# One buffer for caches and states, more staging views, and a reordered start and end in an eight-core encoder layer

## The edit

- The sample caches arrive in one load to a buffer `cch` of 272 columns, and GpSimd copies them to the history buffers. The states are copied by GpSimd back to `cch` and leave in one store (one for the samples, one for the prompt), where there were eight of each. The sample history buffers move from the gate weight's tile to the second weight's (`wpb`) and to `pT[1]`.
- The last ten weight stages go through ten listed views, where they shared four in turn.
- The output weight's eight casts are done by GpSimd (0 to 3), VectorE (4, 5) and ScalarE (6, 7); before, GpSimd did 0 to 3 and VectorE the rest within units 4 and 5.
- Three pairs of gate casts move to units 5 to 7, the last pair to unit 8, and units 4 to 7 have an order of their own on TensorE, ScalarE and VectorE.
- The xn blocks 6, 7 and 8 are issued ahead of output stages instead of behind them, and the first state store goes behind all weights.
- Beyond unit 35, the transposes of the next block stand between gate and second product, and the last block runs in two halves of 512 columns: gate and second product, tanh, multiply and add (on VectorE, where the other blocks' add is on GpSimd), square, final and store.

The core of the diff, in its order: buffers and views, TensorE, ScalarE, VectorE, GpSimd, SyncE.

```diff
 
-        SUV = wgb[:, 5:8, :].bitcast(F32).rearrange("p k n -> p (k n)")
-        US = [SUV[:, c * 136:(c + 1) * 136].rearrange("p (s t) -> p s t", s=4) for c in range(4)]
-        VS = [SUV[:, 544 + g * 192:544 + (g + 1) * 192].rearrange("p (s t) -> p s t", s=4) for g in range(4)]
+        SUV = wpb[:, :, :].bitcast(F32).rearrange("p k n -> p (k n)")
+        SU3 = pT[1][:, :, :].bitcast(F32).rearrange("p k n -> p (k n)")
+        US = [SU3[:, c * 136:(c + 1) * 136].rearrange("p (s t) -> p s t", s=4) for c in range(3)]
+        US += [SUV[:, 768:904].rearrange("p (s t) -> p s t", s=4)]
+        VS = [SUV[:, g * 192:(g + 1) * 192].rearrange("p (s t) -> p s t", s=4) for g in range(4)]
+
+        cch = sb("cch", [128, 272], F32)
+        cu = cch[:, 0:32].rearrange("p (c s t) -> p c s t", c=4, s=4)
+        cv = cch[:, 32:272].rearrange("p (g s t) -> p g s t", g=4, s=4)
+        cup = cch[:, 0:8].rearrange("p (c t) -> p c t", c=4)
+        cvp = cch[:, 8:68].rearrange("p (g t) -> p g t", g=4)
...
+        rest_views = [V_XO + 1, V_XO + 2, V_XO + 3, V_YT[0], V_YT[1], V_TH, V_GFIN, V_PIN, V_XO + 1, V_XO + 2]
         stages = first + rest
         view_of = {w: n % NV for n, w in enumerate(first)}
-        view_of.update({w: rest_views[n % 4] for n, w in enumerate(rest)})
+        view_of.update({w: rest_views[n] for n, w in enumerate(rest)})
         use_no = {}
         STG_USES = [0] * NV
...
                             proj(take("hA", n, r), winA, c, r, hnTh, HALO, pe_hA)
-                    if n in tr_at and not n_by_dma(tr_at[n]):
+                    if n in tr_at and not n_by_dma(tr_at[n]) and not 4 <= n < 8:
                         n_transposes(tr_at[n])
                 elif n in w_at:
                     wout(w_at[n])
-                if n in g_at:
+                if n == NALL - 1:
+                    e.wait_ge(v_oT, o_on_pe(RL + 1))
+                    for hf in range(2):
+                        gate_half(RL, hf)
+                        ple_half(RL, hf)
+                elif n in g_at:
                     gate(g_at[n])
+                    if n > NU:
+                        o_transposes(w_at[n])
                     ple(g_at[n])
                 if 8 <= n <= NU:
                     pool_mm(n - 1)
                 if 1 <= n < NU:
                     for r in (2, 3):
                         proj(take("A", n, r), winA, c, r, src, T, pe_a)
-                if 1 <= n < 8:
+                if 1 <= n < 4:
                     pool_mm(n - 1)
                 if n < NU:
                     if n in w_at:
@@ -545,9 +576,13 @@
                         wait_converted(e, ("in", c, 4))
                         wait_converted(e, ("in", c, 5))
                         proj(take("hB", n), winB, c, 0, hnTh, HALO, pe_hB)
+                    if 4 <= n < 8:
+                        n_transposes(tr_at[n])
                     proj(take("B", n, 0), winB, c, 0, src, T, pe_b)
                     proj(take("B", n, 1), winB, c, 1, src, T, pe_b)
-                if n in w_at and not o_by_dma(w_at[n]):
+                if 4 <= n < 8:
+                    pool_mm(n - 1)
+                if n <= NU and n in w_at and not o_by_dma(w_at[n]):
                     o_transposes(w_at[n])
 
...
 
+            def square3_half(hf):
+
+                x = xo[:, RL % NXO, hf * 512:(hf + 1) * 512]
+                e.wait_ge(v_addl, hf + 1)
+                e.activation(out=hn[RL % 2][:, hf * 512:(hf + 1) * 512], in_=x, func=AF.Square,
+                             accum_out=st3[:, RL + hf:RL + hf + 1]).then_inc(a_sq3, 1)
...
+                silu_a(n)
+                if n < 3:
+                    convert_in(("in", n + 1, 2))
+                    convert_in(("in", n + 1, 3))
+                if n in norm_at:
+                    scale1(norm_at[n])
+                e.wait_ge(pe_hB, n + 1)
+                e.activation(out=VP[gof(n)][:, 0, 0:16], in_=bank("hB", n)[:, 0:HALO], func=AF.Copy).then_inc(a_hv, 1)
+                v_copy(n)
+                silu_b(n)
+                if n < 3:
+                    convert_in(("in", n + 1, 5))
+            for k in (6, 7):
+                convert(("out", k), woutb[:, k, :])
+            for n in range(4, NS_DONE):
+                u_copy(n)
+                square1(norm_at[n])
+                conv0(n)
+                silu_a(n)
+                v_copy(n)
+                scale1(norm_at[n])
+                if n >= 5:
+                    convert_gate(2 * (n - 5) + 1)
+                silu_b(n)
+            for n in range(NS_DONE, NU):
+                u_copy(n)
                 conv0(n)
...
-            for n in range(NU, NALL):
+            for n in range(NU, NALL - 1):
                 if n > NU:
                     square3(g_at[n - 1])
-                if n in w_at:
-                    cast_h(w_at[n])
-                    square2_end(w_at[n])
+                cast_h(w_at[n])
+                square2_end(w_at[n])
                 tanh(g_at[n])
-            square3(g_at[NALL - 1])
+            square3(RL - 1)
+            e.wait_ge(g_p2, RL + 1)
+            e.wait_ge(a_sq3, RL)
+            for hf in range(2):
+                tanh_half(RL, hf)
+            for hf in range(2):
+                square3_half(hf)
 
 
...
                                            op1=ALU.mult).then_inc(v_gp, 1)
+
+            def gate_add_last(hf):
+                x = xo[:, RL % NXO, hf * 512:(hf + 1) * 512]
+                t = th[:, hf * 512:(hf + 1) * 512]
+                e.wait_ge(a_th, 2 * RL + hf + 1)
+                e.wait_ge(pe_p, 2 * RL + hf + 1)
+                e.scalar_tensor_tensor(out=t, in0=t, scalar=1.0, in1=bank("P", RL, hf)[:, :], op0=ALU.add,
+                                       op1=ALU.mult).then_inc(v_gp, 1)
+                e.wait_ge(v_gp, 2 * RL + hf + 1)
+                e.tensor_tensor(out=x, in0=x, in1=t, op=ALU.add).then_inc(v_addl, 1)
...
+                convert_out(k)
+            for n in range(4, NS_DONE):
+                u_mul(n)
+                stat1(norm_at[n])
+                taps(n)
+                b_mul(n)
+                copy_hnT(tr_at[n])
+                pooled(n - 1)
+                if n >= 5:
+                    convert_gate(2 * (n - 5))
+                if gof(n) < 2:
+                    window_sum(n)
+                mix_b(n - 1)
+            for n in range(NS_DONE, NU):
                 if n - 1 in w_at:
                     if not o_by_dma(w_at[n - 1]):
                         copy_hbT(w_at[n - 1])
                     stat2(w_at[n - 1])
-                if n == 9:
+                if n == NS_DONE + 1:
+                    e.wait_ge(g_st, 8)
                     for k in (0, 1):
                         convert(("ple", k), wpb[:, k, :], 0.5)
-                if n == 0:
-                    e.wait_ge(pe_th, 1)
-                    e.tensor_copy(out=hnTh[:], in_=TR[:, :].rearrange(
-                        "p (k t) -> p k t", k=8)[:, :, 0:HALO]).then_inc(v_hT, 1)
...
+                    convert_gate(6)
+                add_out(w_at[n])
                 if n in g_at:
                     stat3(g_at[n])
                     final(g_at[n])
-                if n >= 8 and gof(n) < 2:
+                if gof(n) < 2:
                     window_sum(n)
-            for n in range(NU, NALL):
+            for n in range(NU, NALL - 1):
                 copy_hbT(w_at[n - 1])
                 if n == NU:
                     stat2(w_at[n - 1])
                     pooled(n - 1)
-                if n in w_at:
-                    add_out(w_at[n])
+                add_out(w_at[n])
                 if n > NU:
                     stat3(g_at[n - 1])
                     final(g_at[n - 1])
-                if n in w_at:
-                    stat2(w_at[n])
+                stat2(w_at[n])
                 gate_ple(g_at[n])
                 if n == NU:
                     mix_b(n - 1)
-            stat3(g_at[NALL - 1])
-            final(g_at[NALL - 1])
+            copy_hbT(RL)
+            gate_add_last(0)
+            gate_add_last(1)
+            stat3(RL - 1)
+            final(RL - 1)
+            a0, a1 = st3[:, RL:RL + 1], st3[:, RL + 1:RL + 2]
+            e.wait_ge(a_sq3, RL + 1)
+            e.tensor_scalar(out=a0, in0=a0, scalar1=1.0 / D, scalar2=EPS, op0=ALU.mult, op1=ALU.add).then_inc(v_s3a, 1)
+            e.wait_ge(a_sq3, RL + 2)
+            e.wait_ge(v_s3a, 1)
+            e.scalar_tensor_tensor(out=a0, in0=a1, scalar=1.0 / D, in1=a0, op0=ALU.mult, op1=ALU.add).then_inc(v_s3, 1)
+            e.wait_ge(g_p3, RL + 1)
+            for hf in range(2):
+                final_half(hf)
 
 
...
 
+            def state_of(n):
+
+                c, g = n % 4, gof(n)
+                e.wait_ge(d_states, 16)
+                e.wait_ge(v_u, n + 1)
+                e.tensor_copy(out=cup[:, c, :], in_=UP[c][:, 0, 512:514]).then_inc(g_st, 1)
+                e.wait_ge(a_v, n + 1)
+                e.tensor_copy(out=cvp[:, g, :], in_=VP[g][:, 0, 513:528]).then_inc(g_st, 1)
+
```

(135 more changed lines are left out.)

162 lines of the change are left out of this document (70 added, 92 removed).

## The program it belongs to

```python
def layer(h, p, conv_hist, pool_hist, ...):
    hn = rmsnorm(h, g_mix)
    hA, bA, cA, zA, vB, zB = split(hn @ w_in)          # six times 512 columns
    # short gated conv, width 3, history of 2 rows
    u = cA * hA
    uu = concat([conv_hist, u])
    c = uu[0:T] * conv_w[0] + uu[1:1+T] * conv_w[1] + uu[2:2+T] * conv_w[2] + conv_b
    yA = bA * c * silu(zA)                             # new_conv = uu[-2:]
    # trailing means over windows 2/4/8/16 minus the token, history of 15 rows
    pooled = window_sum(concat([pool_hist, vB])) / count - vB
    yB = (pooled @ pool_w) * pool_scale * silu(zB)     # new_pool = last 15 rows
    h = h + concat([yA, yB]) @ w_out
    gate = sigmoid(rmsnorm(h, g_ple) @ w_ple_gate)
    return h + (p @ w_ple) * gate, new_conv, new_pool
# then y = rmsnorm(h, g_final)
```

## Baseline

| what | value |
|---|---|
| median of 3 runs | 707.24 us (706.38 to 711.35) |
| the profiled execution, its own time | 707.29 us |
| its span, the slowest of 8 cores | 705.8 us (cores 696.6 to 705.8) |
| TensorE (PE) busy | 635.1 us, 90% of the span |
| ScalarE, VectorE, GpSimd busy | 351.7, 336.9 and 266.0 us |
| HBM read and written by the core | 62.02 and 17.48 MB |
| DMA packets, of these under 512 B | 82155, 62112 |

### Profiler output for the unedited kernel

How to read it: one execution, slowest core, us unless ns; L and a number is a source line. 1 busy time by engine, 2 the same in 40 slices (tenths; PEclk the granted TensorE clock), 3 DMA queues, 4 the chain that set the end, 5 groups by cost and what they waited for, 6 DMA issues and landing times.

```text
span 705.8 us, 11092 instructions; the slowest of 8 cores (696.6 to 705.8 us)
## 1 busy us (share of the span) xinstructions
PE 635.1 (90%) x3208; PEld 296.3 (42%) x3208; DVE 336.9 (48%) x586; ACT 351.7 (50%) x588; POOL 266.0 (38%) x307
## 2 busy tenths in 40 slices
PE   1878767369999999999999999999999999999992
PEld 1334553124444444444444444444444444444441
DVE  3355652144544454545554455445454554454553
ACT  4356442325555555555555555555555444444452
POOL 2042420315336533453335432643254325423443
PEclk9999998689999999999999999999999999999997
DMA  8899556986433643454434344534453322231122
GB/s 251 204 337 317 176 177 48 61 190 253 122 114 76 164 101 110 119 150 111 108 108 141 119 119 120 150 121 120 119 120 90 90 75 84 75 105 61 61 94 86
DMA packets 82155, 92.55 MB, mean 131 GB/s; under 512 B 62112, under 2 KB 62880, under 8 KB 82096
## 3 DMA queue, kind: packets, MB, share of 16 engines
q1 hardware_dynamic: 32464, 79.51, 37.8%
q10 hardware_dynamic: 49632, 12.33, 10.4%
HBM read 62.02 MB, written 17.48 MB: 113 GB/s over the span
## 4 chain that ended last, share of the span: by engine, by line
PE 78%; DMA 11%; SPq 4%; issue 2%; DVE 2%; ACT 1%; POOL 1%; POOLq 0%; ACTq 0%; DVEq 0%
PE PB L410 42%; PE PB L481 16%; PE PB L466 15%; DMA xn<-xp 5%; PE PB L494 4%; DMA yT<-w_in 3%; DMA xo<-w_ple 2%; SPq L1141 1%; SPq L1174 1%; PE PB L454 1%; POOL xo L1048 1%; ACT winA L671 1%; SPq L1173 0%; PE TR L429 0%; POOL st L997 0%
## 5 line engine op out<-in xcount | busy, mean ns | idle before, releaser
L410 PE MATMUL PB<-hnT,winA 128*128 128x512 bf16 x992 | 230.8, 387 | 7.8 <-ACT winA L671 7.8
L997 POOL TENSOR_TENSOR st<-st,nh 128x1 f32<-128x1 f32 x99 | 57.2, 577 | 281.4 <-DVE st L752 147.8
L410 PEld LDWEIGHTS PB<-hnT,winA 128*128 128x128 bf16 x992 | 98.2, 99 | 128.8 <-issue 17.5
L481 PE MATMUL PB<-wgb,hbT 128*128 128x512 bf16 x528 | 121.3, 383 | 1.8 <-DVE hbT L777 1.4
L466 PE MATMUL PB<-woutb,yT 128*128 128x512 bf16 x512 | 115.7, 379 | 1.2 <-DVE yT L873 1.2
L410 PE MATMUL PB<-hnT,winB 128*128 128x512 bf16 x512 | 115.7, 379 | 0.0
L1048 POOL TENSOR_TENSOR xo<-xo,th 128x1024 f32<-128x1024 f32 x33 | 77.7, 2353 | 31.7 <-DVE th L791 31.7
L481 PEld LDWEIGHTS PB<-wgb,hbT 128*128 128x128 bf16 x528 | 51.9, 99 | 65.6 <-issue 4.9
L784 DVE TENSOR_TENSOR xo<-PB,xo 128x512 f32<-128x512 f32 x66 | 45.5, 691 | 63.7 <-PE PB L466 63.7
L466 PEld LDWEIGHTS PB<-woutb,yT 128*128 128x128 bf16 x512 | 49.9, 98 | 60.8 <-issue 1.4
L410 PEld LDWEIGHTS PB<-hnT,winB 128*128 128x128 bf16 x512 | 49.9, 98 | 59.4
(11 more groups left out here) (108 smaller groups left out, 587.4 us busy)
## 6 DMA issues: line engine op xcount, KB each, us to landing
xn<-xp SPq DMA_DIRECT2D x32, 512.0 KB, 6.0
xo<-xp SPq DMA_DIRECT2D x32, 512.0 KB, 3.5
yp<-xo SPq DMA_DIRECT2D x32, 512.0 KB, 2.9
xo<-w_in SPq DMA_DIRECT2D x9, 512.0 KB, 13.6
pin<-ppT SPq DMA_DIRECT2D x8, 512.0 KB, 5.9
yT<-w_in SPq DMA_DIRECT2D x6, 512.0 KB, 10.9
xo<-w_gate SPq DMA_DIRECT2D x6, 512.0 KB, 11.4
th<-w_in SPq DMA_DIRECT2D x3, 512.0 KB, 11.8
```

Of the source, the lines that this page charges most:

```text
L410: mm = e.matmul(dst[:, 0:n], lhsT=wts[:, c, k, r * 128:(r + 1) * 128], rhs=src[:, k, 0:n], start=(k == 0), stop=(k == 7))
L481: mm = e.matmul(b[:, :], lhsT=hbT[:, k, :], rhs=wgb[:, k, hf * 512:(hf + 1) * 512], start=(k == 0), stop=(k == 7))
L997: e.tensor_tensor(out=col, in0=col, in1=nh[:, :], op=ALU.pow).then_inc(done, 1)
```

## On the chip

Faster: a run takes 4.8% less time than it did.

The kernel after takes 674.98 us (673.29 to 695.25, 4 runs) against 707.66 us before (706.38 to 711.35, 4 runs). Runs in which the cores of one die had a lower granted clock and took longer, as the one of 695.25 us, are left out of all ratios and of the medians given for the experiments. The ratio is 0.952, with an interval of 0.9475 to 0.957. The profiled execution took 674.8 us, its span is 673.3 us, and the eight cores lie between 670.6 and 673.3 us.

The account below looks back on a forecast made before the run. TensorE was taken to bound the long middle (400.00 us busy in 400 us), with the gain in the idle stretch before it. Sum: 707 - 24 - 6 - 4 - 3 + 2 = 672 us, range 662 to 685.

Parts of the forecast that it names:

- A standing load queue makes the hole: From 80 to 168 us TensorE idles 33 us because loads stand behind SyncE's in-order waits and eight small state stores.
- two late loads with the stores between issue and landing: Before unit 8's end of waiting: xn block 20.07 us, w_ple stage 14.45 us, eight state stores of 15.8 us each between.
- the 110 us of the forecast: After the change, the load queue should stay near full rate until about 110 us, and unit 8 start without a pause.
- Ten views serve the ten remaining stages: Last ten weight stages: a view each ends SyncE's waits for views; one of three remedies behind the 24 us gain.
- I keep about 9 us of idle time there: In the four sample units 9 of 33 us TensorE idle time stay, so 24 us are gained.
- 6 us by the clock: From 80 to 168 us, matmuls stretched some 8 us by the low clock; about 6 us of that gained.
- the way in which the prediction said it could fail: Gate stages and casts on VectorE and ScalarE delay the sample units: idle 40 us, time 710 us; slower given 0.02.
- The start, about 4 us: In the weight-bound start, 122 GB/s from 20 to 30 us, one cache load instead of small ones saves some 4 us.
- The end, about 3 us: Last block by halves replaces the 2.35 us GpSimd add and halves square, final and store: about 3 us gained.
- 2 us lost to copies and GpSimd chains: New copies and longer chains on GpSimd take back 2 us of the gain.

## Looking back

### Why the prediction was nearly right

I forecast 672 us (662 to 685) and 674.98 us was measured. The main cause of the gain is the buffer part of the change: eight small state stores stood in the load queue, behind an xn block and ahead of the last gate stages, in a queue that was late already. With nothing but the compact buffer, its single load and its single store, the kernel before fell from 705.6 to 686.9 us, 18.7 of the 32 us, and the time from the first output product to the first gate product fell from 32.4 to 11.45 us. The forecast named the right place and came within 3 us, but partly by luck, as its terms were off in both directions. The terms of the sum:

- **A standing load queue makes the hole: right, but it takes two things.** The prediction named both the waiting SyncE and the state stores, and treated them as one. With the old load order and output casts put back alone the kernel took 4.2 us more, with the eight small stores put back alone 6.5 us, and with both 17 to 18 us. Together, the last gate stage took 22.04 us to land, and ScalarE stood 17.57 us for it. That the parts do not add is measured; the following reason is read from the traces. With the stores alone, the gate stage behind them was issued at 107.35 us and landed some 8 us later, 12 us ahead of the first gate product. With the late queue alone, all gate stages were issued by 94 us with no store among them. The prediction's reading of two late loads with the stores between issue and landing fits the xn block (20.07 us); the w_ple stage (14.45 us) was issued 5.7 us behind the last of them and landed only after the first gate product had begun, so the gate stage issued at 135.38 us was the second load that counted. After the change the DMA engines were full until 90 us (share 0.99 from 80 to 90 us) and empty from 100 to 110 us (0.01), so all weights were in sooner than the 110 us of the forecast.
- **"Ten views serve the ten remaining stages": failed as a cause.** With four views in turn the kernel took 674.5 us, no different. SyncE then waits for views, 10.9 us at the longest, but TensorE's waits stay about as they were; the gate casts now stand in units 5 to 7.
- **"I keep about 9 us of idle time there" and 6 us by the clock: mis-sized.** This was the term with the largest error. From the first sample matmul to the first gate product TensorE was idle for 33.2 us before and 13.5 us after (71.36 - 38.19 and 50.06 - 36.57), so 19.7 us were gained where 24 were forecast. Its busy time there fell by 1.6 us, not 6, as the granted clock also dips after the change (0.87 from 82 to 100 us, 0.92 from 100 to 121 us). The 6 us had been taken as busy time times the missing clock, but much of the low clock falls on idle time: between the first output product and the first gate product 66 matmuls took 13.82 us at a mean clock of 0.75 before and 11.43 us at 1.00 with the buffer part alone, 2.4 us and not a quarter of 13.82 (3.5 us). The stretch gave 21.3 us for a forecast of 30, and the buffer part alone gives 20.2 of them (71.36 to 51.17 us). Part of the new idle time is made by the change itself:

```profile
73.55 1.06 PE L428 MATMUL PB<-hnTS,winB 128*128 128x128 bf16 x16
82.19 0.58 PE L472 MATMUL PB<-tB,pwb 128*128 128x512 bf16 x1 [7.58 <-DVE tB L938]
```

```profile
74.33 1.06 ACT L710 ACTIVATE woutb<-pin 128x1024 bf16<-128x1024 f32 x1 [1.78 <-DMA pin<-w_out]
76.26 1.06 ACT L710 ACTIVATE woutb<-xo 128x1024 bf16<-128x1024 f32 x1 [0.87 <-DMA xo<-w_out]
77.22 0.26 ACT L675 ACTIVATE pT<-PB 128x128 f32<-128x128 f32 x1
```

  These are lines of the timelines of TensorE and ScalarE after the change. ScalarE casts the last two output stages ahead of unit 4 and waits for them to land; its first work for unit 4 comes at 77.22 us. VectorE's pooling of unit 3 now stands behind unit 4's work, and TensorE waits 7.58 us for it. This chain is read from the trace and was not tried by itself. With load order and casts as before, a wait of 4.32 us stays at that place, so the casts are not all of it. It is a small form of the way in which the prediction said it could fail, a delay of the sample units: they took 24.85 us before and 28.68 us after.
- **The start, about 4 us: mis-sized, 7.9 us measured.** Putting the eight cache loads back cost 4.7 us, close to the forecast of 4, but not in the way forecast. At the start of the sample tile they made only 1.8 us (74.67 against 72.85 us in the variant with four views), and the compact load in the kernel before gained only 1.5 us there (77.73 against 79.22 us); the rest of the 4.7 us came later, as a longer wait for VectorE. Four variants of the kernel after, among them those with the old load order, casts and stores, started the sample tile between 72.7 and 73.1 us, so 1.5 us of the 7.9 may belong to this one execution (71.32 us). What is left, some 5 us between 77.73 and 72.85 us, goes with something that all those have in common. In unit 1 ScalarE now casts the next unit's weights ahead of scaling an xn block, and TensorE's wait for these casts ahead of unit 2 is 4.36 us in the kernel before with the compact buffer, 0.74 us after and 1.37 us in a variant that starts the tile at 73.06 us. That fits, but it was not isolated.
- **The end, about 3 us: right.** From the first gate product to the end of the span lie 555.2 us before and 555.0 us with the buffer alone, but 551.9 us after and 551.5 to 552.0 us in all five variants that have the last block by halves. That is 3.3 us, for the halves and the moved transposes together. The add is 0.69 us a half on VectorE for one of 2.35 us on GpSimd. Lines of the timeline of the last block, after:

```profile
664.10 0.68 DVE L859 SCALAR_TENSOR_TENSOR th<-th,PB 128x512 f32<-128x512 f32 x1
664.28 0.63 ACT L659 ACTIVATE hn<-xo 128x512 bf16<-128x512 f32 x1 [0.63 <-DVE xo L862]
664.82 0.19 ACT L659 ACTIVATION_READ_ACCUMULATOR hn<-xo 128x1 f32 x1
664.89 0.69 DVE L862 TENSOR_TENSOR xo<-xo,th 128x512 f32<-128x512 f32 x1
...
665.67 0.63 ACT L659 ACTIVATE hn<-xo 128x512 bf16<-128x512 f32 x1 [0.67 <-DVE xo L862]
...
666.45 1.29 DVE L874 SCALAR_TENSOR_TENSOR xo<-xo,st,gfin_sb 128x1024 f32<-128x1024 f32 x1 [0.81 <-POOL st L1099]
```

  The two halves overlap on VectorE and ScalarE. The line at 666.45 shows that a little is left: VectorE does the final product of the block before (1.29 us) while the last block's statistics wait.
- **2 us lost to copies and GpSimd chains: not seen.** GpSimd's busy time rose from 266.0 to 269.1 us, and no wait of TensorE names it.

The sum came out as 21.3 + 7.9 + 3.3 = 32.5 us where 30 + 4 + 3 - 2 = 35 was forecast: the middle was too large by 8.7, the start too small by 3.9, and the 2 us were not needed. These errors partly cancel.

### What to carry to other kernels

- When one instruction stream issues all loads, look for the issue that stands longest and for the small transfers behind it, and judge them together: here 4.2 and 6.5 us became 17 to 18 us when they met. Putting back one part at a time underrated both; adding one part to the kernel before showed the cause at once.
- Pack histories, caches and states to one row per partition before they go to memory, and store them behind the last weight. Giving them a buffer that no weight shares came with it here; what that gives alone was not measured.
- Look at what stands behind a cast that waits for a landing. The new load order and cast places took a 22 us stall off SyncE, but by the trace ScalarE now waits 1.78 and 0.87 us for two stages ahead of work that other engines need. Placing these casts later was not tried.

### What the runs showed of the hardware

- Small stores cost more of the DMA engines here than small loads. With the load order, casts and state stores put back, the engines were over fully busy from 110 to 120 us (share 1.48) at 6 GB/s. The eight stores are 136 KB together, in rows of 8 and 60 bytes; the trace counts 3855 packets under 512 B between 98 and 115 us. The eight cache loads of the same form dent the start less: share 0.75 at 123 GB/s between 20 and 30 us, and they landed in 3.8 us (30 KB) where such stores took 15.8 us before; what else was under way differs between the two. The same 136 KB from one buffer, 1088 bytes a partition, landed in 6.0 us. The Trainium skill ("DMA: Bandwidth & Descriptors", Specifications) puts the least size for full rate at 512 B and says that below it the engine reads, modifies and writes; that fits stores which suffer more than loads, though no run here separates that mechanism.
- An issue can hold SyncE itself while many transfers are under way. Single state stores took 5.76 and 7.32 us to issue in the kernel before and 6.21 us in the variant with both parts put back, where most issues take 0.33 to 0.7 us. It is not the stores alone: one small cache load took 6.49 us at the start of the kernel before, the 512 KB gate stage behind the stores 6.99 us in that variant, and one 512 KB weight stage 4.73 us at the start of the kernel after. All later loads wait behind such an issue.
- A load that is issued among small stores is delayed though it is large itself: the xn block issued half a microsecond ahead of the first of them took 20.07 us to land, where the median of all xn loads is 6.0 us.
- TensorE's granted clock (1.00 is its level of 2.4 GHz, 0.50 that of 1.2 GHz) averaged 0.76 and 0.75 in the two stretches of the hole before, in which it was idle for 22.6 of 46.5 us. After the change it still dips, to 0.87 and 0.92 in two stretches between 82 and 121 us, while TensorE goes from idle gaps back to full work: the 16 matmuls at the start of unit 8 take 5.30 us, where the next such groups take 3.61 to 3.62 us.
